# Two decoder layers with expert retrieval: three routing groups, output projection by rows, causal key blocks only, a third kept query chunk, 4 KB of descriptor memory

**Trace summary.** How to read it: one execution, slowest core, us unless ns; L and a number is a source line. 1 busy time by engine, 2 the same in 40 slices (tenths; PEclk the granted TensorE clock), 3 DMA queues, 4 the chain that set the end, 5 groups by cost and what they waited for, 6 DMA issues and landing times.

```text
span 3101.8 us, 31713 instructions
## 1 busy us (share of the span) xinstructions
PE 2677.0 (86%) x9120; PEld 1455.8 (47%) x9120; DVE 2212.8 (71%) x5824; ACT 1227.7 (40%) x3719; POOL 1298.1 (42%) x1071
## 2 busy tenths in 40 slices
PE   7679898898978988789988998889898898987777
PEld 6545454454535545355454554545454554533222
DVE  5587757977579766697668975697757977577444
ACT  3135433354343534235333443434433354333333
POOL 1033444334443444333444444433444334445775
PEclk9789999999989999899999999989999999988999
DMA  6299999999999999999999999999999999999998
GB/s 241 84 365 408 402 420 417 377 420 399 420 395 385 412 406 419 402 389 412 412 420 382 409 403 420 419 373 402 401 420 415 378 420 405 420 387 377 420 420 367
DMA packets 170272, 1212.98 MB, mean 391 GB/s; under 512 B 20592, under 2 KB 20592, under 8 KB 24688
## 3 DMA queue, kind: packets, MB, share of 16 engines
q0 software_dynamic: 147456, 1073.81, 85.2%
q1 hardware_dynamic: 22640, 137.15, 10.9%
HBM read 1208.78 MB, written 2.10 MB: 390 GB/s over the span
## 4 chain that ended last, share of the span: by engine, by line
PE 41%; DVE 26%; DMA 13%; issue 8%; POOL 8%; ACT 4%; DVEq 0%; SPq 0%; POOLq 0%; ACTq 0%
PE acc L986 27%; DMA ring<-uv,eidx 12%; POOL ring L537 8%; DVE ring L1483 8%; PE ps L782 6%; PE ps L790 4%; DVE arena L1393 3%; DVE arena L1386 2%; DVE mix L1311 1%; DVE big L1399 1%; PE ps L871 1%; PE ps L857 1%; DVE big L1448 1%; DVE arena L1450 1%; DVE big L1446 1%
## 5 line engine op out<-in xcount | busy, mean ns | idle before, releaser
L986 PE MATMUL acc<-ring,diag 128*128 128x512 f32 x4096 | 1966.1, 631 | 329.1 <-ACT diag L741 328.8
L537 POOL DMA_INDIRECT ring<-uv,eidx x1024 | 1289.6, 1259 | 1779.7 <-PE acc L986 1403.1
L1483 DVE CUSTOM_DVE_ANT_0 ring<-xn,ring 128x1024 f32<-128x1024 f32 x1024 | 1224.8, 1223 | 655.8 <-DMA ring<-uv,eidx 645.6
L986 PEld LDWEIGHTS acc<-ring,diag 128*128 128x128 f32 x4096 | 793.8, 201 | 1400.4 <-issue 838.6
L733 ACT ACTIVATE gel<-dots 128x1 f32<-128x1 f32 x1024 | 205.5, 201 | 1183.1 <-DVE dots L1483 1180.5
L741 ACT ACTIVATE diag<-ident,acts 128x128 f32<-128x128 f32 x1024 | 411.0, 401 | 63.1 <-PE acc L986 30.5
L735 ACT ACTIVATE acts<-gel,gates 128x1 f32<-128x1 f32 x1024 | 301.7, 295 | 33.3
L782 PE MATMUL ps<-wr,xT 128*128 128x256 f32 (+3 forms) x1536 | 299.5, 349 | 10.5 <-ACT xT L578 5.9
L782 PEld LDWEIGHTS ps<-wr,xT 128*128 128x128 f32 x1536 | 260.1, 193 | 62.8 <-issue 23.9
L790 PE MATMUL ps<-xT,wr 128*128 128x128 f32 x1280 | 154.9, 281 | 8.6 <-ACT xT L578 5.9
L790 PEld LDWEIGHTS ps<-xT,wr 128*128 128x128 f32 x1280 | 151.5, 196 | 22.3 <-issue 11.5
(11 more groups left out here) (250 smaller groups left out, 1349.4 us busy)
## 6 DMA issues: line engine op xcount, KB each, us to landing
wr<-w_all SPq DMA_DIRECT2D x96, 1024.0 KB, 9.1
ring<-uv,eidx POOLq DMA_INDIRECT x1024, 11.9
wr<-w_all SPq DMA_DIRECT2D x8, 1056.0 KB, 12.5
wr<-w_all SPq DMA_DIRECT2D x16, 512.0 KB, 7.9
wr<-w_all SPq DMA_DIRECT2D x8, 640.0 KB, 8.5
kept<-w_all SPq DMA_DIRECT2D x4, 1024.0 KB, 23.3
pmat<-mats SPq DMA_DIRECT2D x2, 1408.0 KB, 14.3
prow<-rows SPq DMA_DIRECT2D x2, 1252.0 KB, 12.6
```

The lines of the kernel that those rows point to most:

```text
L537: nc.gpsimd.indirect_dma_start(out=ring[:, s * 2 * D:(s + 1) * 2 * D], out_offset=None, in_=uv[:, :], in_offset=bass.IndirectOffsetOnAxis( ...
L986: last = T.matmul(acc[:, n * 512:(n + 1) * 512], diag[:, d * P:(d + 1) * P], ring[:, a:a + 512], start=False, stop=False, skip_group_check ...
L1483: V_.tensor_tensor_reduce(out=u_row, in0=xn(u)[:, :], in1=u_row, scale=1.0, scalar=0.0, op0=ALU.mult, op1=ALU.add, accum_out=dots[:, s:s + ...
```

**Old kernel.**

- time, median of 3: 3101.18 us (3099.47 to 3103.83)
- the profiled execution, time: 3103.51 us
- its span in the profile: 3101.8 us
- PE, DVE, ACT, POOL busy: 86%, 71%, 40%, 42%
- DMA: 1212.98 MB, mean 391 GB/s
- queue of the gathers: 1073.81 MB, 85.2% of 16 engines
- queue of weights and the rest: 137.15 MB, 10.9% of 16 engines
- mean granted TensorE clock: 0.941 of full speed

**Computes.**

```python
for l in range(DEPTH):                       # DEPTH = 2, SEQ = 512, D_MODEL = 1024, float32
    hn = rmsnorm(x, norm1_g[l])
    proj = hn @ w_in[l]                      # 2472 columns, split among four branches
    out_a = mla_mixer(...)                   # causal latent attention, 4 heads
    out_b = mlstm_mixer(...)                 # mLSTM, 4 heads
    out_c = spatial_gating_mixer(...)        # gating in chunks of 128 positions
    out_d = conv_module_mixer(...)           # causal depthwise convolution, 31 taps
    mix = jnp.concatenate([out_a, out_b, out_c, out_d], axis=-1)
    x = x + mix @ w_out[l]                   # 1024 x 1024
    x = x + peer_ffn(rmsnorm(x, norm2_g[l]), p_w_q[l], p_sub_keys[l], p_u[l], p_v[l])

def peer_ffn(x, w_pq, sub_keys, u_emb, v_emb):   # 8 heads, 128 x 128 experts, top 16 a head
    q = (xt @ w_pq).reshape(t, PEER_HEADS, 2, PEER_HALF)
    sc = jnp.einsum('thpd,hpnd->thpn', q, sub_keys)
    s1, i1 = lax.top_k(sc[:, :, 0], 16)
    s2, i2 = lax.top_k(sc[:, :, 1], 16)
    cand = (s1[..., :, None] + s2[..., None, :]).reshape(t, 8, 256)
    top_s, top_i = lax.top_k(cand, 16)
    experts, gates = ..., jax.nn.softmax(top_s, axis=-1)
    # for each token: 128 experts
    a = jnp.einsum('tkd,td->tk', u_emb[experts], x)
    return jnp.einsum('tk,tkd->td', jax.nn.gelu(a) * gates, v_emb[experts])
```

**Change tried.** Routing works on three groups of heads (0-1, 2-4, 5-7); the third has its own buffers, so that it can be worked on while `arena` and `big` serve the mixer part. The output projection is cut by rows of `w_out`, one chunk of 256 rows for each branch, in the order A, D, C, B; each branch is transposed by itself. Attention leaves out key blocks that lie wholly in the future. Three chunks stay on chip for a layer, and the first three chunks of a unit wait for the last use of their slot alone. The schedule is rearranged, buffers and PSUM banks are moved to suit, and the memory for descriptors of indirect DMAs is set to 4096.

```diff
-ROUTED = ((0, 2), (2, PH))
+ROUTED = ((0, 2), (2, 5), (5, PH))
+OWN = 2
+BRANCH_ROWS = (0, 3 * GW, 2 * GW, GW)
+TURNED = (2, 3, 2, 1)
-KEPT = 2
+KEPT = 3
...
+def past(u):
+    return u % BLOCKS + 1
...
                 def load_weights(u, first=0, end=STREAMED):
-                    if u != 0 or c >= WSLOTS:
+                    if c >= WSLOTS:
                         sp.wait_ge(chunk_done, nth(u, NW, c + 1 - WSLOTS))
+                    elif u > 0:
+                        last = max(range(c, STREAMED, WSLOTS))
+                        sp.wait_ge(chunk_done, nth(u - 1, NW, last + 1))
...
# GpSimd, turn: the gathers wait for the indices of their group
+                    for g, (lo, hi) in enumerate(ROUTED):
+                        if n == lo * TOPK:
+                            pool.wait_ge(eidx_ready, nth(u, len(ROUTED), g + 1))
...
# TensorE, attend (exp, masked maximum and the copies are cut in the same way)
-                    for k in range(BLOCKS):
+                    for k in range(past(u)):
...
-            def mix_transposes(u):
-                pe.wait_ge(mix_ready, nth(u, 1, 1))
-                transposes(mix, u, 1)
+            def mix_transposes(u, n):
+                pe.wait_ge((oA_done, mix_ready, sg_ready, gated_ready)[n], nth(u, 1, 1))
+                b = BRANCH_ROWS[n]
+                for i in range(2):
+                    last = T.transpose(bank(TURNED[n], i * P, (i + 1) * P), mix[:, b + i * P:b + (i + 1) * P],
+                                       ident[:, :])
...
             def w_out(u, n):
-                tokens_by(AFTER_C + n, 0, 256, bank(2 + n // 2, n % 2 * 256, n % 2 * 256 + 256))
+                pe.wait_ge(mixT_ready, nth(u, 4, max(3, n + 1)))
+                for k in range(2):
+                    for half in range(2):
+                        last = T.matmul(bank(2 + half), xT[:, (k0 + k) * P:(k0 + k + 1) * P],
+                                        w[:, k, half * 512:(half + 1) * 512], start=(n == 0 and k == 0),
+                                        stop=(n == 3 and k == 1), skip_group_check=True)
...
 SCHEDULE = [
...
-    "dve.hidden",
-    "dve.swish0 dve.sg",
-    "dve.swish1 act.swish dve.gateb dve.swish2",
-    "pe.mixT act.mixT pe.out0",
-    "pe.out1",
-    "pe.out2",
-    "pe.out3",
-    "dve.norm2 act.norm2",
-    "dve.xn2 pe.norm2 act.norm2T pe.q0",
-    "act.q0 pe.sc0 act.sc0 pe.q1",
-    "pe.q2 act.q1 dve.r0a",
-    "pe.q3 dve.r0b dve.r0c",
-    "act.q23 pe.sc1 act.sc1 dve.r0d act.gates0",
-    "dve.r0e dve.r0f",
-    "",
-    "",
+    "act.PT dve.r2a",
...
+    "act.decay dve.decay dve.swish0 dve.vn pe.scores pe.sg",
+    "act.swish dve.swish1 dve.sg dve.weigh pe.num",
+    "act.mixT1 act.mixT2 dve.swish2 dve.hidden dve.r2b pe.mixT1 pe.mixT2",
+    "dve.r2c pe.out0",
+    "act.gates2 dve.gateb dve.r2d pe.out1 pe.mixT3 pe.out2",
+    "act.mixT3 dve.r2e dve.r2f",
     "pe.out3",
+    "act.norm2 dve.norm2",
+    "act.norm2T dve.xn2 pe.norm2",
+    "pe.q0",
+    "act.q0 act.sc0 pe.sc0 pe.q1",
+    "act.q1 dve.r0a dve.r0b pe.q2",
+    "act.q2 act.sc1 dve.r0c pe.sc1 pe.q3",
+    "act.q3 act.sc2 dve.r0d pe.sc2",
+    "act.gates0 dve.r0e dve.r0f",
+    "",
+    "",
+    "",
 ]
...
-    nc = bacc.Bacc("TRN2", target_bir_lowering=False, num_devices=1)
+    nc = bacc.Bacc("TRN2", target_bir_lowering=False, num_devices=1, dynamic_dma_scratch_size=4096)
```

More of the change, by code:

```diff
@@ L95 @@
 LAPS = SLOTS // (2 * RING)
-LATE_LINKS = 23
-DVE_LINKS = 170
+LATE_LINKS = 46
+DVE_LINKS = 168
 ACT_LINKS = 1
@@ L107 @@
     "act.norm1 dve.r1a",
-    "dve.xn1 pe.norm1 act.norm1T dve.r1b",
-    "dve.setup act.rope pe.D0 dve.r1c",
-    "pe.D1 act.D pe.A0 dve.r1d act.gates1",
+    "act.norm1T dve.xn1 dve.r1b pe.norm1",
+    "act.rope dve.setup dve.r1c pe.D0 pe.D1",
+    "act.D act.gates1 dve.r1d pe.A0",
     "dve.glu dve.r1e pe.A1",
[L112 to L122, removed]
-    "dve.hidden",
-    "dve.swish0 dve.sg",
-    "dve.swish1 act.swish dve.gateb dve.swish2",
-    "pe.mixT act.mixT pe.out0",
-    "pe.out1",
-    "pe.out2",
-    "pe.out3",
-    "dve.norm2 act.norm2",
-    "dve.xn2 pe.norm2 act.norm2T pe.q0",
-    "act.q0 pe.sc0 act.sc0 pe.q1",
-    "pe.q2 act.q1 dve.r0a",
-    "pe.q3 dve.r0b dve.r0c",
-    "act.q23 pe.sc1 act.sc1 dve.r0d act.gates0",
-    "dve.r0e dve.r0f",
+    "act.A dve.conv0 dve.r1f",
+    "act.lat act.Q dve.lat dve.conv1 dve.conv2 pe.Q pe.lat",
+    "act.bconv dve.bconv dve.qk pe.B0",
+    "dve.mask dve.conv3 pe.B1 pe.qkT",
+    "act.B act.qkT act.bgate dve.bgate dve.conv4 dve.bin pe.S",
+    "act.exp dve.max dve.conv5 pe.C0 pe.PV pe.bqk",
+    "act.PT dve.r2a",
+    "act.bqk act.rows dve.oA dve.rows dve.conv6 pe.C1 pe.mixT0",
+    "act.C act.mixT0 dve.conv7 dve.vn0 pe.cols pe.ydT",
+    "act.decay dve.decay dve.swish0 dve.vn pe.scores pe.sg",
[4 more added lines that the diff above has]
+    "act.mixT3 dve.r2e dve.r2f",
+    "pe.out3",
+    "act.norm2 dve.norm2",
[7 more added lines that the diff above has]
+    "",
     "",
@@ L268, in bank, with base, of_heads @@
             return ps[p0:p1, n * 512 + a:n * 512 + b]
+        def base(g):
+            return ROUTED[OWN][0] if g == OWN else 0
         def of_routed(t, g, width):
+            lo, hi = ROUTED[g]
+            return t[g == OWN][:, (lo - base(g)) * width:(hi - base(g)) * width]
+        def of_heads(t, g, width):
             lo, hi = ROUTED[g]
@@ L365, in build @@
         mix_ready = sem("mix_ready")
+        sg_ready = sem("sg_ready")
+        gated_ready = sem("gated_ready")
+        mixT_ps = sem("mixT_ps")
+        mixT_ready = sem("mixT_ready")
         h2_ready = sem("h2_ready")
@@ L405, in interleave @@
                 handoff(u)
-            for group in range(FIRST_LAPS * PER_LAP):
+            for group in range(len(mine)):
                 for piece, late in mine[group]:
@@ L412, in interleave @@
                 turn(UNITS - 1, group // PER_LAP, group % PER_LAP)
[L413 to L417, removed]
             close(UNITS + 1)
@@ L513, in _ @@
                                     pattern=[[1, P]], channel_multiplier=-1)
[L514 to L517, removed]
+            v = sel[:, :].rearrange("p (h n) -> p h n", h=HEADS)
+            nc.gpsimd.affine_select(out=v, in_=v, compare_op=ALU.not_equal, fill=1.0, base=0,
+                                    pattern=[[-1, HEADS], [0, P]], channel_multiplier=1)
             nc.gpsimd.iota(key_i[:, :], pattern=[[1, SEQ]], base=0, channel_multiplier=0)
@@ L605, in latents @@
             def latents(u):
+                if u > 0:
+                    act.wait_ge(eg_norm_ready, nth(u - 1, len(ROUTED), OWN))
                 act.wait_ge(chunk_done, nth(u, NW, AFTER_A))
@@ L701, in queries_out @@
                 act.wait_ge(chunk_done, nth(u, NW, AFTER_OUT + hi // 2))
-                sc.activation(mix[:, lo * P:hi * P], bank(4 + lo // 4, lo % 4 * P, (hi - 1) % 4 * P + P),
+                sc.activation(mix[:, lo * P:hi * P], bank(lo // 4, lo % 4 * P, (hi - 1) % 4 * P + P),
                               ACT.Copy).then_inc(qpT_ready, 1)
             def key_scores_out(u, g):
+                if g == OWN and u > 0:
+                    act.wait_ge(eg_norm_ready, nth(u - 1, len(ROUTED), OWN + 1))
                 act.wait_ge(sc_ps, nth(u, len(ROUTED), g + 1))
@@ L708, in key_scores_out @@
                 for half in range(2):
-                    to = (2 * lo + half * (hi - lo)) * KEYS
+                    to = (2 * (lo - base(g)) + half * (hi - lo)) * KEYS
                     for h0 in range(lo - lo % 4, hi, 4):
@@ L712, in key_scores_out @@
                         n = (b - a) * KEYS
-                        last = sc.activation(big[:, to:to + n],
+                        last = sc.activation(key_sc[g == OWN][:, to:to + n],
                                              bank(2 + h0 // 4 * 2 + half, (a - h0) * KEYS, (b - h0) * KEYS), ACT.Copy)
@@ L855, in scores @@
                 pe.wait_ge(pB_ready, nth(u, 1, 1))
+                n = past(u) * P
                 for hd in range(HEADS):
-                    last = T.matmul(bank(2 + hd), qT[:, hd * P:(hd + 1) * P], KT[:, hd * SEQ:(hd + 1) * SEQ],
+                    last = T.matmul(bank(2 + hd, 0, n), qT[:, hd * P:(hd + 1) * P], KT[:, hd * SEQ:hd * SEQ + n],
                                     start=True, stop=True)
@@ L945, in conv_transposes @@
                     clear_acc().then_inc(row_used, RING)
-            def mix_transposes(u):
-                pe.wait_ge(mix_ready, nth(u, 1, 1))
-                transposes(mix, u, 1)
-                pe.wait_ge(xT_ready, nth(u, 6, 4))
+            def mix_transposes(u, n):
+                pe.wait_ge((oA_done, mix_ready, sg_ready, gated_ready)[n], nth(u, 1, 1))
+                b = BRANCH_ROWS[n]
+                if n == 0:
+                    pe.wait_ge(PT_ready, nth(u, HEADS, HEADS))
+                for i in range(2):
+                    last = T.transpose(bank(TURNED[n], i * P, (i + 1) * P), mix[:, b + i * P:b + (i + 1) * P],
```

(62 more changed lines are left out.)

125 lines of the change are left out of this document (66 added, 59 removed).

**Effect.** Faster: a run takes 2.5% less time than it did.

The changed kernel takes 3023.23 us (median of 4 runs, 3021.0 to 3027.16), the kernel before 3101.11 us on the same terms. The ratio is 0.9752, with a 95% interval of 0.9739 to 0.9764: 2.5% or 78 us faster.

A forecast was written before the change was run, and what follows sets the result against it. The prediction took the DMA engines as the bound from first gather to last, with a VectorE, ScalarE and TensorE chain before. Gains of 15.5 + 5 + 8 + 9 = 37.5 us turned 3101 into 3064 us, range 3040 to 3088 us.

The forecast's parts named there:

- the term for the dips between the gathers: Between gathers in all units: routing in pieces of three heads and longer index slack gain 9 us; last unit's dip 6.5 us.
- busy all the time: From 1240 to 1620 us: DMA engines never idle, moving 407 GB/s; with gathers alone they reach 420 GB/s.
- The mechanism: Routing between gathers: pieces of three heads block VectorE for shorter times, part of the 9 us taken for all units.
- the key blocks in later units: Units after the first: attention savings, like the projection's, lie under the gathers and are worth nothing.
- the bytes: Weight loads: a third kept chunk removes six loads, 6.3 MB, worth 15.5 us at 407 GB/s, all on the path.
- unit 0: Chain before the first gather: 5 us from dropped key blocks and 8 us from hiding about half the output projection.
- The term of the projection: Unit 0, after the last branch: about half of the 16.59 us output projection, 8 us, is hidden.
- their term: Unit 0 attention: three of four key blocks drop out, saving 5 us with the masked maximum in it.
- the descriptor memory: GpSimd's gather issue: waits for freed descriptors could cost 205 us, some 3270 us in all; held unlikely, slower at 0.08.

**Why the forecast was wrong.**

**The main cause of the gain.** The largest part is that the routing of the late heads was spread over the unit: 36 of the 78 us. Before, six heads were routed in the first gaps between gathers; there VectorE was busy 51.97 of 54 us, and the transfers ran at 349 GB/s instead of 420. With three heads there and three heads later, VectorE is busy 35.89 of 45 us and the rate is 420 GB/s. With the routing alone put back, the kernel took 3059.5 us, 36 us more than the changed one's 3023.2 us. With three groups kept, but the third group's pieces moved into the first gaps, it took 3102.9 us, the time of the kernel before: the place of the pieces counts, and shorter pieces alone gain nothing. Why it is even slower than with the two old groups stays open.

The rest of the gain is an earlier first gather (17.3 us), fewer bytes (13 us), and smaller losses between the gathers. From the first gather to the last the transfers fell short of full rate (421 GB/s) by 114.2 us before and by 65.8 us after, 48.4 us less. Putting the routing back raises the shortfall by 28.1 us, so some 20 us came from elsewhere. Putting the key blocks back raises it by 17.4 us, but most of that where the kernel before lost next to nothing. A unit's 128 gathers, taken in 32 pieces of four, show where: pieces 14 to 17 and 28 to 31, counted from 0, lost 5.7 us a unit before and 0.5 us after, and they stay at 0.4 to 0.6 us whichever of these is put back alone: the routing, the key blocks, two kept chunks, or the projection behind the last branch. Against that stand new losses in pieces 10 to 13 and 18 to 20, 7.4 us a unit where 0.5 us stood. Which part of the rearranged schedule closed the former was not tested.

**The step that failed** is the term for the dips between the gathers: the forecast put all of them at 9 us, and they measured 48.4 us, 28.1 us of it by the routing. The term was worked out from one dip, 6.5 us in the last unit, and "lesser dips" were assumed elsewhere. They were not less: the first seven units lost 12.0 to 17.7 us each, the last 8.7 us. The forecast had also read that the DMA engines are "busy all the time" from 1240 to 1620 us. They were, by their share of 1.00; but at 407 GB/s, where 420 was reached elsewhere. A busy share is no proof of full rate: the rate was the number to trust, and it fell short most where VectorE was busy 96% of the time. The mechanism was half right. The forecast had the routing as what holds the gathers back, but held that pieces of three heads help because each blocks VectorE for a shorter time; in the first gaps such shorter pieces gave 3102.9 us.

The Trainium skill, page "Perfetto Trace Analysis", section "Optimization Strategy", says that a kernel can have several regimes in which another engine is the most contended one. The trace agrees: over the span VectorE is busy 71%, in that stretch 96% (51.97 of 54 us).

**Also wrong: the key blocks in later units.** The forecast said that attention and projection lie under the gathers after unit 0 and "are worth nothing". With all key blocks put back the kernel took 3045.1 us, 22 us more. In its trace, 27.3 us longer, the first gather came 9.0 us later and the rest came between the gathers: 5.6 us in the unit that leaves out three blocks, 1.2 to 4.1 us in those that leave out one or two, -0.5 and 1.7 us in those that leave out none. With the projection's first three chunks behind the last branch the kernel took 3080.1 us, 57 us more, only 8.8 us of it ahead of the first gather. There the chunks that wait in their slots hold up the next weight loads just when no gather can start: in 7 us of such a wait the DMA engines moved 74 GB/s instead of 425. Work off the critical path still sets when VectorE comes to the dot products and when slots come free.

**Right: the bytes.** Six loads of 1.049 MB less were put at 15.5 us. With two kept chunks the kernel took 3036.2 us, 13 us more.

**Too small: unit 0.** The forecast had 5 us from the key blocks and 8 us from hiding half of the output projection; put back one at a time they cost 9.0 and 8.8 us of the start, and the first gather came 17.3 us earlier. The term of the projection was about right: 6.88 us of it are left behind the last branch where 16.59 us stood. The blocks gave nearly twice their term. The exponentials and the product with V, which the forecast put at 4.9 us, gave 3.9 us; the masked maximum and the product with the keys, now out of the chain, gave most of the rest.

**Right: the descriptor memory.** The way in which the forecast saw a slower kernel possible was GpSimd waiting for freed descriptors. The kernel before with the descriptor memory of 4096 alone took 3100.5 us beside 3098.9 us without it, ratio 1.0001 (0.9991 to 1.0011). The Trainium skill, page "SBUF — State Buffer", section "SBUF size: 192, 224, or 256?", puts the reserve for these descriptors at 16 KiB a partition. Here 4 KiB, a quarter of it, served up to eight gathers of 128 rows in flight without measurable cost.

**A loss that the change brought.** GpSimd now waits for the third group's indices before the 81st gather of a unit, 11.68 us in unit 4. Pieces 18 to 20, around it, lose 4.4 us a unit where they lost 0.1 before; with the routing put back they lose nothing. The wait itself is not the loss: in piece 19, which holds most of it, weight loads keep the rate at 426 GB/s. The losses stand in piece 18, ahead of the wait, and in piece 20, behind it (2.4 and 2.0 us). The forecast did not look for this, and routing the third group a gap or two earlier was not tried.

**What to carry to other kernels.**

Where several engines work between transfers, count the bound gap by gap: compare the rate in GB/s with the best one that the trace shows, and put beside it the busy time of every engine in that stretch; a DMA share of 1.00 can hide a loss of 3%, and the loss repeats with every unit. Spread side work so that no gap holds more of one engine's work than the transfers of that gap last, and mind that each piece also has a last date, and that a buffer which waits to be used keeps the next transfer from starting: here 57 us hung on the place of three chunks of the projection, and 80 us on that of six routing pieces. Price a dip once per repetition before calling it small.

**What was not expected of the hardware.**

Where gathers were only delayed, the share of busy DMA engines fell much less than the rate: in pieces 2 to 5 of unit 4 before it is 0.91 to 0.97 at 336 to 367 GB/s, and over 380 us it is 1.00 at a mean of 407 GB/s, where 420 was reached elsewhere. Where the transfers stopped for a while the share followed: 0.71 at 298 GB/s and 0.18 at 74 GB/s, both with the projection late. Why the share stays high in the first case was not tested. A quarter of the descriptor memory changed neither the issue on GpSimd (1230 ns against 1259 ns) nor the time.
